# A hybrid decoder block on 8 cores: normalisation of x amid the first projections, a reordered scan plan, and the scan's gate product on GpSimd

### What is the reference?

```python
xn = rms_norm(x, norm_w)
q, k, v, z_attn, z_ssd, xbc, dt_raw, gate_logits = split(xn @ w_in)
attn  = dilated_mixture_attention(partial_rope(q), partial_rope(k), v)   # 3 groups of heads, dilation 1, 4, 16
y_attn = (attn * silu(z_attn)) @ w_attn_br
xbc   = silu(causal_depthwise_conv(xbc))                                  # 4 taps
y     = ssd_scan(xbc, dt) + xs * d_skip                                   # chunks of 128, 64 heads in 8 groups
y_ssd = rms_norm(y * silu(z_ssd)) @ w_ssd_br
out   = rms_norm(x + (g0 * y_attn + g1 * y_ssd) @ w_out)                  # g0, g1: sigmoid gates
```

### Which lines change?

- **Head.** x comes in the order own half first (`XORD`), four input and three bf16 buffers. Its steps are now items of `ATT`: `xq` (square and mean), `xr` (root, reciprocal, scale), `xt` (transposes), `xe` (ScalarE copies PSUM to `xnT`). The norm weight is spread over the partitions by four small products once and multiplied in with the scale on VectorE. Projections start as soon as the blocks they read are there (`X_NEEDED`): za of head blocks 0 and 1 (moved from steps (0,1) and (1,1)), q, the own half's k, then the other k and v. The angles are computed once on 128 partitions by 256 (9 operations behind block 3) and reach the tables by one DMA to DRAM and four back, issued by ScalarE.
- **Weight queue.** The second and third tile wait for blocks 5 and 7 of x. In the scan GpSimd issues a tile's DMA at the unit behind the last use of its buffer.
- **Scan order.** C's convolution moves to slot 2, the gate to slot 5, z to slots 10, 12, 14, 15; x takes 3, 4, 6 to 9, 11, 13.
- **Rows of the sums** are loaded two chunks ahead of `f1` in place of one.
- **Gate product** (L1430) moves from VectorE to GpSimd, in `f2`; VectorE's next `f2` waits for it before it writes `t1`.

```diff
+        self.xin = [carve(o, [128, D], F32) for o in (16384, 32768, 65536, 86016)]
+        self.xsb = [carve(o, [128, D], BF16) for o in (4096, 73728, 109568)]
...
+XORD = list(range(8, 16)) + list(range(8))
+def first_step():
+    def x(kinds, n):
+        return [("x" + k, n) for k in kinds]
+    qk = attn_units(0, 2)
+    za = [("za", hb, q) for hb in range(2) for q in range(2)]
+    q, k, v = qk[:2], qk[-4:], qk[2:-4]
+    klo = [("qk", "k", 0, 2, ((0, lo, lo + 512), (1, lo, lo + 512))) for lo in (0, 512)]
+    out = x("qrt", 0) + x("qrt", 1) + x("qe", 2)[:1] + x("e", 0) + x("rt", 2) + x("q", 3) + x("e", 1) + x("rt", 3) + x("e", 2) + x("e", 3)
+    out += x("qr", 4) + [za[0]] + x("t", 4) + x("qrt", 5) + x("q", 6) + x("e", 4) + x("rt", 6) + x("q", 7) + x("e", 5) + x("rt", 7) + x("e", 6) + x("e", 7)
+    out += [za[1]]
+    prev = []
+    for u, ns in ((za[2], (8,)), (za[3], (9,)), (q[0], (10,)), (q[1], (11,)), (k[1], (12, 13)), (k[3], (14, 15))):
...
+    for u in klo + v:
...
+            x = [("conv", g, i, h) for i in range(4) for h in range(2)]
+            z = [("z", g, wt, q) for q in range(2) for wt in range(2)]
+            units = [("conv", g, 4, 0), ("conv", g, 4, 1), ("conv", g, 5, 1), x[0], x[1], ("gate", 8 + g), x[2], x[3], x[4], x[5], z[0], x[6], z[1], x[7], z[2], z[3]]
...
             csb_dma(0, 0)
+            csb_dma(0, 1)
         elif it[0] == "f1":
             _, g, c = it
-            nx = g * 8 + c + 1
+            nx = g * 8 + c + 2
...
+        elif kind == "xe":
...
+            A.activation(out=m.xnT[:, :, t0:t0 + 128], in_=bank(4 + 2 * (n % 2), 2).bitcast(BF16).rearrange("p (k t) -> p k t", k=KC),
+                         func=AF.Copy).then_inc(*ev.sig("x_normed", "xnT", n))
+            if n == 3:
+                A.wait_ge(*ev.at("angle"))
...
+            V.scalar_tensor_tensor(out=m.xsb[n % 3], in0=m.xin[n % 4], scalar=rs, in1=m.nw_b, op0=ALU.mult, op1=ALU.mult).then_inc(*ev.sig("x_scaled", "x scaled", n))
+            if n == 3:
+                angles()
...
@@ dve_program, f2
+            if q:
+                V.wait_ge(*ev.at("ygb", *before(g, c)))
...
-            V.tensor_tensor(out=m.ygb[q % 2], in0=m.t1, in1=m.z_tm[:, c, :], op=ALU.mult).then_inc(*ev.sig("y_gated", "ygb", g, c))
...
@@ pool_program
+        if i in (1, 2):
+            P.wait_ge(*ev.at("xin", 2 * i + 3))
         w_dma(i)
+    used = {WLASTUSE[i]: i for i in WLASTUSE}
+    free = WI["dt",]
     for it in PLAN:
-        if it in FIRST:
-            w_dma(FIRST[it] + 2)
-        if it[0] == "f1":
+        if it[0] in ("conv", "gate", "z"):
+            if free is not None:
+                w_dma(free + 3)
+            free = used.get(("halo mm", it[1]) if it[0] == "conv" and it[2] == 5 else ("proj",) + it)
+        if it[0] == "f2":
...
+            P.wait_ge(*ev.at("skip added", g, c))
...
+            P.tensor_tensor(out=m.ygb[q % 2], in0=m.t1, in1=m.z_tm[:, c, :], op=ALU.mult).then_inc(*ev.sig("y_gated", "ygb", g, c))
+        elif it[0] == "f1":
```

More of the change, by code:

```diff
@@ L278, in attn_plan @@
         first.append(len(slots))
-        slots += [[u] for u in attn_units(*st)]
+        if st != (0, 2):
+            slots += [[u] for u in attn_units(*st)]
     first.append(len(slots))
@@ L290, in attn_plan @@
                 slots[b + 4].append(("s5", hb, g, i))
-    out = []
+    out = first_step()
     for sl in slots:
@@ L367, in ssd_plan @@
             if g < 8:
-                if 2 <= s <= 11:
+                if s >= 2 and units[s - 2][0] == "conv" and units[s - 2][2] != 5:
                     out.append(("tr",) + units[s - 2][1:])
-                if s in (5, 7, 9, 11):
-                    out.append(("hist", g, (s - 5) // 2))
+                if s >= 3 and units[s - 3] in x[::2]:
+                    out.append(("hist", g, units[s - 3][2]))
                 if g == 0 and s in (1, 2):
@@ L382, in ssd_plan @@
                 out.append(("f1", g, 0))
-            if g < 8 and 1 <= s <= 11:
+            if g < 8 and s >= 1 and units[s - 1][0] == "conv":
                 out.append(("silu",) + units[s - 1][1:])
@@ L625, in tile @@
         return m.W3[i % 3]
[L628 to L638, removed]
-    free[6] = free[7] = ("xnT", NB - 1)
+    PE.wait_ge(*ev.at("nw"))
+    PE.wait_ge(*ev.at("pick"))
+    for n in range(4):
+        ins = PE.matmul(out=bank(n), lhsT=m.pick[0:4, n, :], rhs=m.nw_row[0:4, :], start=True, stop=True)
+    ins.then_inc(*ev.sig("nw_spread", "nw mm"))
+    for n in range(4):
+        free[n] = ("nw_b",)
     for it in ATT:
         kind = it[0]
-        if kind == "qk":
+        if it in X_NEEDED:
+            PE.wait_ge(*ev.at("xnT", X_NEEDED[it]))
+        if kind == "xt":
+            n = it[1]
+            pb = 4 + 2 * (n % 2)
+            PE.wait_ge(*ev.at("x scaled", n))
+            wait_bank(pb)
+            for j in range(KC):
+                ins = PE.transpose(out=bank(pb, 2).bitcast(BF16)[:, j * 128:(j + 1) * 128], in_=m.xsb[n % 3][:, j * 128:(j + 1) * 128], identity=m.ident)
+            ins.then_inc(*ev.sig("x_transposed", "xT", n))
+            free[pb] = free[pb + 1] = ("xnT", n)
+        elif kind == "qk":
             _, name, hb, g, parts = it
@@ L931, in act_program @@
     bank, cst = m.bank, m.cst
-    A.wait_ge(*ev.at("cst"))
-    for tb in range(NB):
-        A.wait_ge(*ev.at("xin", tb))
-        if tb >= 2:
-            A.wait_ge(*ev.at("xT", tb - 2))
-        A.activation(out=m.xsb[tb % 2], in_=m.xin[tb % 2], func=AF.Square, accum_out=m.stat[:, tb:tb + 1]).then_inc(*ev.sig("x_squared", "x squared", tb))
-        rs = m.stat[:, 16 + tb:17 + tb]
-        A.wait_ge(*ev.at("x mean", tb))
-        A.activation(out=rs, in_=rs, func=AF.Sqrt).then_inc(*ev.sig("x_root", "x root", tb))
```

210 lines of the change are left out of this document (126 added, 84 removed).

### Where does the old version spend its time?

One profiled execution on the slowest core, in us unless ns is written; L12 is line 12 of the kernel. 1 busy time (PEld: TensorE's weight loads), 2 busy tenths in 40 slices (PEclk: granted clock), 3 DMA queues, 4 the chain that ended last, 5 costly groups with the idle time before them and its releaser, 6 DMA issues.

```text
span 2862.6 us, 45957 instructions; the slowest of 8 cores (2828.6 to 2862.6 us)
## 1 busy us (share of the span) xinstructions
PE 2499.0 (87%) x16226; PEld 1469.5 (51%) x16226; DVE 1635.8 (57%) x2208; ACT 1257.0 (44%) x2515; POOL 325.1 (11%) x317
## 2 busy tenths in 40 slices
PE   1299988988988998999899888989898969999998
PEld 1266665664655564464546464645454534444443
DVE  4646557558466654539596867777786825211133
ACT  2213433333333345448576767666675735200012
POOL 0000000000000001001111111111111112233310
PEclk9999999999999999999999999999999989999999
DMA  6312432343341348242535243434343479867674
GB/s 178 122 30 54 84 64 49 73 70 63 68 81 45 65 65 136 35 84 54 100 60 90 59 87 73 80 73 78 82 78 74 86 160 138 162 119 133 119 164 144
DMA packets 206207, 255.87 MB, mean 89 GB/s; under 512 B 120544, under 2 KB 164064, under 8 KB 191456
## 3 DMA queue, kind: packets, MB, share of 16 engines
q0 software_dynamic: 131472, 130.30, 31.7%
q1 hardware_dynamic: 74512, 122.64, 14.2%
HBM read 348.19 MB, written 35.00 MB: 134 GB/s over the span
## 4 chain that ended last, share of the span: by engine, by line
PE 57%; DVE 19%; DMA 10%; issue 10%; ACT 3%; DVEq 1%; SPq 1%; POOL 0%; ACTq 0%; POOLq 0%
PE ps L618 20%; PE ps L653 10%; PE ps L667 9%; PE ps L781 8%; DVE arena L1377 6%; PE ps L902 3%; DMA arena<-CSd 3%; PE ps L678 2%; DMA Gd<-arena 1%; DMA xnT<-w_o 1%; DMA Std<-arena 1%; DVE arena L1351 1%; DMA arena<-Std 1%; DVE arena L1244 1%; PE ps L634 1%
## 5 line engine op out<-in xcount | busy, mean ns | idle before, releaser
L618 PE MATMUL ps<-xnT,wbf 128*128 128x512 bf16 x4352 | 993.0, 388 | 12.1 <-DVE arena L1328 9.2
L618 PEld LDWEIGHTS ps<-xnT,wbf 128*128 128x128 bf16 x4352 | 428.3, 100 | 532.5 <-issue 64.1
L653 PE MATMUL ps<-xnT,wbf 128*128 128x512 bf16 (+1 forms) x2048 | 440.0, 374 | 27.8 <-DVE arena L1244 24.8
L1377 DVE SCALAR_TENSOR_TENSOR arena<-arena,cst_s 128x1024 f32<-128x1024 f32 x264 | 344.2, 1304 | 38.0 <-ACT arena L1057 19.3
L653 PEld LDWEIGHTS ps<-xnT,wbf 128*128 128x128 bf16 x2048 | 193.7, 99 | 252.8 <-issue 41.7
L667 PE MATMUL ps<-wbf,xnT 128*128 128x256 bf16 x2368 | 277.7, 280 | 22.5 <-DVE arena L1244 22.4
L667 PEld LDWEIGHTS ps<-wbf,xnT 128*128 128x128 bf16 x2368 | 256.7, 124 | 38.0 <-issue 24.0
L1501 POOL DMA_DIRECT2D wbf<-wt x145 | 111.9, 772 | 1429.6 <-PE ps L653 646.7
L781 PE MATMUL ps<-wbf,xnT 128*128 128x256 bf16 x2048 | 229.8, 274 | 0.1
L781 PEld LDWEIGHTS ps<-wbf,xnT 128*128 128x128 bf16 x2048 | 199.7, 98 | 25.9 <-issue 1.8
L1258 DVE TENSOR_TENSOR arena<-ps,arena 128x512 f32<-128x512 f32 (+1 forms) x96 | 65.9, 687 | 257.4 <-PE ps L710 257.2
(11 more groups left out here) (163 smaller groups left out, 3076.1 us busy)
## 6 DMA issues: line engine op xcount, KB each, us to landing
wbf<-wt POOLq DMA_DIRECT2D x88, 1024.0 KB, 8.9
arena<-CSd SPq DMA_DIRECT2D x64, 512.0 KB, 4.6
wbf<-wt POOLq DMA_DIRECT2D x56, 512.0 KB, 7.5
arena<-x SPq DMA_DIRECT2D x24, 1024.0 KB, 5.9
Od<-arena SPq DMA_DIRECT2D x64, 128.0 KB, 2.4
arena<-Od SPq DMA_DIRECT2D x32, 256.0 KB, 2.8
Gd<-arena SPq DMA_DIRECT2D x32, 256.0 KB, 4.6
arena<-Gd SPq DMA_DIRECT2D x32, 256.0 KB, 7.7
```

The lines of the kernel that those rows point to most:

```text
L618: ins = PE.matmul(out=bank(b0 + tt), lhsT=wb[:, kc, ct * 128:(ct + 1) * 128], rhs=rhs(koff + kc, tt), start=(first and kc == 0), stop=(las ...
L653: ins = PE.matmul(out=bank(b0 + j + n)[:, 0:t1 - t0], lhsT=wb[:, kc, ct * 128:(ct + 1) * 128], rhs=m.xnT[:, kc, t0:t1], start=(kc == 0), s ...
L1377: V.scalar_tensor_tensor(out=m.cacc[k % 2], in0=m.xraw[h][:, t:t + 1024], scalar=cst[:, C_CW + cti * 4 + t:C_CW + cti * 4 + t + 1], in1=m. ...
```

### How fast was the old version?

| | us |
|---|---|
| median of 3 runs (2864.35 to 2875.57) | 2864.47 |
| the profiled execution's own time | 2863.66 |
| its span, slowest core (core 5) | 2862.6 |
| spans of the 8 cores | 2828.6 to 2862.6 |

### Did it help?

Faster: a run takes 5.2% less time than it did.

The changed kernel takes 2721.19 us (median, 2716.33 to 2727.14) beside 2869.35 for the kernel before in the same runs: a ratio of 0.9484, 95% interval 0.9453 to 0.9515. That is 35 us above the forecast of 2686 and inside its range. The profiled execution spans 2720.3 us on its slowest core, 142.3 less than before. Some executions of these kernels are some per cent slower, with the cores of one die at a lower granted clock; every ratio here is of the others.

What follows compares the result with a forecast made beforehand. TensorE was taken to idle in the head behind x's chain and in the scan at group ends, with VectorE no bound on average. Gains of 69 + 101 + 8 = 178 us off 2863.7 gave 2686, range 2635 to 2755.

Steps and rivals of the forecast that it cites:

- Head, 69: Up to the end of step one: ends at 184 us with the za units done, 69 us gained (33 to 83).
- Scan, 101: Seven scan groups: 133 us each, 931 in place of 1032 us, 101 gained (128 to 142 a group).
- 0.5 for C's halo: Scan: 0.5 us for C's halo within TensorE's floor of 125 to 126 us a group.
- y = 6.5: Scan, slower rival: y is VectorE's loss per chunk; at 6.5 a group takes 165 us, the kernel 2909.
- Rows ahead: Scan group's end: the early load removes TensorE's 6.9 us wait; ScalarE is late next, 3 us of wait.
- price of contention: Scan: each GpSimd product costs VectorE 0 to 0.8 us, taken as 0.8; two per chunk, 1.6 us.
- no contention: Scan rival: `f1` doesn't suffer, VectorE loses 1.6 per chunk; 128 us a group, 136 gained, 2651; chance 0.1.
- the scan bound by VectorE and ScalarE: Scan rival: it stays bound by these two engines; 142 us a group, 38 gained, 2749; chance 0.2.
- the early load that isn't early: Scan rival: SP reaches the load late, behind a store; the 6.9 us stay, 2735; chance 0.03.
- the slower case: Scan rival: GpSimd's two products hold VectorE for all their time; slower by 14 us from 160 a group; chance 0.03.
- The half head: Head rival: ScalarE with its table loads holds back the second half's blocks too; 33 gained, 2722; chance 0.12.
- Tail, +8: Tail: the 8 us wait at the first gate goes, only gaps of the DMA engines come back; 8 us gained (0 to 20).

### Why was the prediction right, and where it was off?

- **Head, 69: 70.** The steps held within 4 us each: block 0 landed at 14.4 (12 forecast), the first za unit began at 37.3 (34), the second at 67.1 (65), the v units at 154.8 (156), the step ended at 183.0 (184). Attention lost 1.6 where nothing was priced (0 to 10). The head alone gave 68.7 at the start of the seven groups, so the gain is not given back.
- **Scan, 101: 78.** A group took 136.4, not 133. The sum had 126 of TensorE's work and 7 of waits. Measured on core 3, a group has 129.1 of work and 6.6 of waits, and they are other waits: 2.1 for C's halo, 2.2 for GpSimd's cast, 1.3 for ScalarE's SiLU, and 0.8 behind the exponentials, where 3 were priced. The step that failed is the term "0.5 for C's halo", which has work and no wait: the halo's copy waits for VectorE's taps of the unit ahead, and the granted clock falls behind that gap, for which no term stood. With C one place later the clock stays at 1.00, the work takes 126.7 and a group 131.6, so 4.8 of the 136.4 go with C's place. The kernel before had the wait too, 14.7 us in six groups, and a table of TensorE's waits for one group would have shown it. Two slips of the working change nothing: by its own terms two convolution slots with one history product are 16.2 and not 16.3, and y = 6.5 gives 166 a group and not 165.
- **Rows ahead.** The 6.9 us a group were priced with 3 us of another wait in their place. Measured: rows back cost 8.7 a group in the new order; in the old one rows and product's place together give 6.9 (146.8 to 139.8). The product's place gives nothing in the new order; in the old one it was not tried alone.
- **The gate product.** The forecast let contention give back all that the move takes off VectorE (1.6 for 1.49 and a wait of 0.15). Of 1.35 in the mean 0.70 came back, 0.35 for each of GpSimd's products in place of 0.8; the other 0.65 went into waiting for ScalarE's exponentials. So the price of contention was too high, and the worth of the move was rightly put near zero in the groups for another reason than the one given: VectorE waits for ScalarE there. Of the signs named, GpSimd's product took 1.15 us (1.04), and both lines of `f1` were slower (1.61 for 1.22 and 1.04 for 0.68 in the mean). Of the rivals, "no contention" (128 a group) fell with this, and so did the scan bound by VectorE and ScalarE (142), the early load that isn't early, and the slower case. The half head forecast 2722, which is the time that was measured, but that is chance: the head gave 70 and not 33.
- **The order** gave 3.4 a group, less than the dense slots of VectorE had led me to expect. Of the 78 in the seven groups it gave 23, and rows and product's place 41; the remaining 14.5 came with the head alone, and their cause is open.
- **Tail, +8: -5.5.** A tail longer than 162 us was named as a sign of being wrong, and it came, 168.0. The two waits named went as said. The step that failed is that the gaps of the DMA engines would come back as time and nothing be late next: a weight tile that stands amid the 7 MB holds TensorE for 16.3 us. Nor was the share of 0.98 of the earlier trace rows a floor: with the same bytes in smaller loads the tail was 6.5 us shorter, at a share of 1.05 for 0.98. And the product on GpSimd costs 6 to 7 us here, which no step had.

The differences in gain are +1.0 in the head, -1.6 in the attention part, +1.2 in the first group, -22.6 in the seven, -13.5 in the tail and -0.5 at the end: together -36, from the 178 of the forecast to the 142 measured.

### What carries over to other kernels?

Before work is moved off an engine, look at what ends that engine's idle time in the slots concerned: freed time on VectorE only turned into a longer wait for ScalarE. Look through the short waits of the bound engine that come once in each period, too; the one here was 2 us long, and its place was worth 4.8, in part because the granted clock fell behind it. And a large load that is needed late goes out in pieces between the small ones that are needed soon, since TensorE stood 16 us for a single weight tile amid one burst of 7 MB.

### What did the hardware show that was not expected?

- A gap of 2.0 us on TensorE was followed by 2.5 us at a granted clock of 0.50 and 1.8 us at 0.80, so that five products took 2.29 us. The Trainium skill, "Perfetto Trace Analysis", section "Matmul Optimizations", says that the engine scales its power by use and wants matmuls back to back; the trace agrees.
- Contention between VectorE and GpSimd goes both ways. GpSimd's product took 1150 ns in the median and 1873 at most, its skip product 1037 and 2026, beside 1224 to 2140 on VectorE. The Trainium skill, "SBUF — State Buffer", section "SBUF: two separate sides", calls the shared port a lock that one instruction holds to its end; the steady 1225 of one kernel and the spread up to 2140 of the other agree with an operation that has to wait for part of another's time.
